# A tuned encoder kernel: one root per row tile and products between transposes at the start, and the last projection's first two chunks taken seven eighths ahead

## The chip, the core and the metric

The kernel runs on one core of one Trainium2 chip. The metric is the device time of one execution, in microseconds (us); lower is better. The core has five engines that run their own instruction streams and wait for each other on semaphores: TensorE (PE, with its weight loads shown apart as PEld), VectorE (DVE), ScalarE (ACT), GpSimd (POOL) and SyncE (SP), which here issues all transfers.

## The reference

One step of one encoder layer on 2048 prompt frames and 32 sample frames of width 1024. What matters here is the start and the end of it:

```
def project(x, norm_g, w_in, q_norm_g, k_norm_g):
    z = rms_norm(x, norm_g) @ w_in          # 1024 -> 3328 columns, eight parts
    ...                                     # sb_q, sb_k, sb_v, gate | win_q, win_k, win_v, gate
def combine(x, sb_o, sb_gate, win_o, win_gate, w_out):
    mixed = jnp.concatenate([sb_o.reshape(B, T, SB_WIDTH) * jax.nn.silu(sb_gate),
                             win_o.reshape(B, T, WIN_WIDTH) * jax.nn.silu(win_gate)], axis=-1)
    return x + mixed @ w_out
```

Between them stand stick-breaking attention (8 heads of 64, causal) and window attention (8 heads, 2 key heads, ALiBi, sinks). `rms_norm` multiplies a row by the inverse root of its mean square and by a gain. Everything is float32; each product is made of three, of a rounded high part and a residual low part (`hi*hi + hi*lo + lo*hi`).

## The kernel before

The frames lie in four blocks of 512 rows (`x[0]` to `x[3]`); a block is four row tiles of 128. The first part (`window_part`) does this for each block, and each engine's order is written out by hand:

- ACT squares each row tile and sums it (`square_row`, L329). POOL makes the inverse root (`scale_of`: an add, L280, and a power, L282), for the four row tiles of a block at once. DVE scales each row tile (`scale_row`, L477).
- PE transposes the scaled rows, one of eight column tiles at a time (`turn_x`, four transposes, L605), into one of three banks `xt`. ACT rounds the result into `XH` (`x_hi`, L335), DVE takes the residual into `XL` (`x_lo`, L482), which frees the bank. The 32 sample rows go the same way (L511, L657, L517, L394, L522) and are columns 512 to 543 of block 0.
- A weight chunk of 128 columns is loaded to `w_raw`, rounded by ACT (L71) and its residual taken by POOL (L76), two sets in turn. A take is one output piece: eight atoms of three products each (L104 to L106), one per column tile. Takes 0 and 1 are both halves (272 columns each) of block 0 and the sample with weight set 0; take 2 is the first with set 1. ACT empties the bank after a take (`empty_v`, `empty`).

In the old order all eight tiles of block 0 and the sample are transposed first, then takes 0 and 1 follow whole, and the transposes of block 1 stand between the atoms of takes 2 and 3.

The last part (`stick_breaking_stage`) runs the attention in slots and fills TensorE's stream with pieces of the gate and output projections at numbered slots (`FILL_SPAN`). The output projection of block 3 has eight chunks of 128 columns; each is eight atoms in the order `MIX_ORDER`, so that the atom of the last head pair is the last. A chunk's bank is copied by ACT (`out_copy`, L1993), turned back to rows by four transposes (`flow_rows`, L2166), added to the input by DVE and stored. For the last head pair: SP stores the attention output, loads it and its gate (`load_m`, L1834), POOL multiplies them (`gate_o`, L1937), ACT rounds (L2004) and DVE takes the residual (L2073); only then can the eighth atom run. The weights of a chunk are rounded by ACT (L1388) and POOL (L1392), two chunks ahead, at the slot after the one that chunk's forerunner begins in.

## Time and profile before

| | |
|---|---|
| time, median of 3 runs | 1467.86 us (1462.98 to 1469.8) |
| the profiled execution's own time | 1469.21 us |
| its span, first to last instruction | 1467.3 us, so 1.9 us lie around it |
| mean granted TensorE clock | 0.986 |
| busy | PE 1373.0 us (94%), DVE 1039.4, ACT 892.3, POOL 582.9 |
| first and last of 40 slices of the span | PE 5 and 8 tenths busy; nearly all others 9 |

TensorE is busy nearly everywhere, so the stretches where it is not stand out in the page's slices: the first and the last.

### The profile page before, as it was taken

What the parts mean: (1) busy time and instruction counts of PE and PEld (TensorE: products, weight loads), DVE (VectorE), ACT (ScalarE), POOL (GpSimd) and SP (SyncE); (2) the same over time, 40 slices, a digit from 0 to 9 for tenths busy, and PEclk for the clock granted to TensorE, in tenths of its full rate; (3) what the DMA queues carried; (4) which work ended last, traced back from release to release, by engine and by line L of the source; (5) the groups of instructions that cost most, each with busy time, mean ns of one, the idle gap of its engine ahead of it and who ended that gap; (6) DMA issues with size and microseconds to landing.
All of it is one profiled execution on the core that took longest, in us unless ns stands there. A gap on an engine that the chain in (4) does not pass through costs nothing.

```text
span 1467.3 us, 23505 instructions
## 1 busy us (share of the span) xinstructions
PE 1373.0 (94%) x7794; PEld 1164.0 (79%) x7794; DVE 1039.4 (71%) x1467; ACT 892.3 (61%) x1927; POOL 582.9 (40%) x481
## 2 busy tenths in 40 slices
PE   5999888999999999998989999999999999999978
PEld 4887776888888888898868998778887777777767
DVE  4766665677687675454777778888788898888921
ACT  6743333555555456335767777777777877877821
POOL 2120000211102102234576564766656776565732
PEclk9999999999999999999999999999999999999999
DMA  7125556555555546597878866665755654445533
GB/s 276 38 101 217 224 198 195 152 144 159 164 156 149 161 138 163 160 280 199 228 224 228 244 170 171 201 181 174 220 152 169 197 180 120 119 130 152 175 119 108
DMA packets 267534, 254.37 MB, mean 173 GB/s; under 512 B 22448, under 2 KB 198184, under 8 KB 266648
## 3 DMA queue, kind: packets, MB, share of 16 engines
q1 hardware_dynamic: 267416, 252.88, 58.1%
q8 instruction: 64, 1.05, 0.3%
q14 instruction: 54, 0.44, 0.1%
HBM read 165.84 MB, written 87.16 MB: 172 GB/s over the span
## 4 chain that ended last, share of the span: by engine, by line
PE 40%; issue 6%; POOL 4%; ACT 3%; DVE 2%; DMA 2%; SPq 1%; POOLq 0%; ACTq 0%; DVEq 0%
PE bank L2151 6%; PE c_turn L2118 6%; PE bank L2152 6%; PE bank L2153 6%; PE c_o L2131 4%; PE c_score L2106 4%; PE c_score L2107 3%; PE c_o L2132 3%; POOL c_weight L1930 2%; ACT cache_k_rows L1959 1%; PE bank L2166 1%; DMA gateT<-c_part 1%; ACT f_keep L1956 1%; ACT c_w_hi L1967 1%; POOL c_o_in L1937 1%
## 5 line engine op out<-in xcount | busy, mean ns | idle before, releaser
L1930 POOL TENSOR_TENSOR c_weight<-cache_k_rows,f_kept 128x512 f32<-128x512 f32 (+2 forms) x320 | 306.3, 985 | 72.7 <-PE c_turn L2118 65.6
L104 PE MATMUL bank<-XH,w_w_hi 128*128 128x512 f32 (+1 forms) x736 | 278.1, 378 | 1.9 <-DVE XL L522 1.9
L2039 DVE TENSOR_TENSOR_SCAN f_kept<-f_keep,f_kept,c_score 128x513 f32<-128x513 f32 x192 | 245.3, 1277 | 38.4 <-ACT cache_k_rows L1959 31.8
L106 PE MATMUL bank<-XH,w_w_lo 128*128 128x512 f32 (+1 forms) x736 | 259.7, 353 | 0.0
L105 PE MATMUL bank<-XL,w_w_hi 128*128 128x512 f32 (+1 forms) x736 | 258.8, 352 | 0.0
L1967 ACT ACTIVATE c_w_hi<-c_turn 128x512 fp32r<-128x512 f32 (+1 forms) x320 | 171.7, 537 | 102.9 <-PE c_turn L2118 99.5
L2047 DVE TENSOR_TENSOR c_w_lo<-c_turn,c_w_hi 128x512 fp32r<-128x512 f32 (+1 forms) x320 | 191.5, 598 | 59.0 <-ACT c_w_hi L1967 56.0
L1959 ACT ACTIVATE cache_k_rows<-c_score 128x512 f32<-128x512 f32 (+2 forms) x320 | 173.3, 542 | 39.1 <-POOL c_weight L1930 38.9
L1956 ACT ACTIVATE f_keep<-c_score 128x512 f32<-128x512 f32 (+2 forms) x320 | 171.3, 535 | 9.5 <-PE c_score L2109 6.1
L2118 PE MATMUL c_turn<-ident,c_weight 128*128 128x128 f32 x1088 | 172.8, 274 | 4.3 <-POOL c_weight L1930 3.2
L2118 PEld LDWEIGHTS c_turn<-ident,c_weight 128*128 128x128 f32 x1088 | 133.9, 141 | 36.7 <-POOL c_weight L1930 6.8
L104 PEld LDWEIGHTS bank<-XH,w_w_hi 128*128 128x128 f32 x736 | 141.3, 192 | 20.2 <-issue 2.6
L2106 PE MATMUL c_score<-f_k,f_q 128*128 128x512 f32 (+2 forms) x320 | 142.4, 445 | 13.9 <-DVE f_kept L2039 11.9
L105 PEld LDWEIGHTS bank<-XL,w_w_hi 128*128 128x128 f32 x736 | 141.4, 192 | 17.4 <-issue 3.9
L106 PEld LDWEIGHTS bank<-XH,w_w_lo 128*128 128x128 f32 x736 | 140.5, 191 | 18.5
L76 POOL TENSOR_TENSOR w_w_lo<-w_w_raw,w_w_hi 128x1024 fp32r<-128x1024 f32 x18 | 43.3, 2408 | 265.4 <-ACT w_w_hi L71 265.4
L2131 PE MATMUL c_o<-c_w_hi,f_v 128*128 128x512 f32 (+1 forms) x320 | 118.9, 372 | 17.9 <-issue 17.4
L2039 DVE TENSOR_TENSOR_SCAN f_kept<-f_keep,c_score 128x128 f32<-128x128 f32 (+3 forms) x128 | 104.5, 817 | 32.3 <-ACT cache_k_rows L1959 26.4
L2107 PE MATMUL c_score<-f_k,f_q 128*128 128x512 f32 (+2 forms) x320 | 117.7, 368 | 0.0
L2132 PE MATMUL c_o<-c_w_lo,f_v 128*128 128x512 f32 (+1 forms) x320 | 117.5, 367 | 0.0
L490 DVE RECIPROCAL a_root<-a_root 128x512 f32<-128x512 f32 (+1 forms) x25 | 68.8, 2750 | 37.3 <-ACT a_root L349 37.3
L1392 POOL TENSOR_TENSOR w_w_lo<-w_w_raw,w_w_hi 128x1024 fp32r<-128x1024 f32 x23 | 55.4, 2407 | 93.7 <-ACT w_w_hi L1388 93.7
(257 smaller groups left out, 2949.2 us busy)
## 6 DMA issues: line engine op xcount, KB each, us to landing
f_k<-k_parts SPq DMA_DIRECT2D x80, 256.0 KB, 4.2
f_v<-v_parts SPq DMA_DIRECT2D x80, 256.0 KB, 2.8
w_w_raw<-in_w_in SPq DMA_DIRECT2D x35, 512.0 KB, 4.6
f_q<-q_parts SPq DMA_DIRECT2D x64, 256.0 KB, 5.1
v_parts<-b_vpart SPq DMA_DIRECT2D x16, 512.0 KB, 3.5
c_gate_in<-gateT SPq DMA_DIRECT2D x32, 256.0 KB, 3.6
c_o_in<-oT SPq DMA_DIRECT2D x32, 256.0 KB, 4.3
f_w_raw<-in_w_out SPq DMA_DIRECT2D x16, 512.0 KB, 4.2
```

Of the source, the lines that this page charges most:

```text
L104: pe.matmul(out, w.hi[n][:, dt, :], xh, start=(dt == 0), stop=False)
L105: pe.matmul(out, w.hi[n][:, dt, :], xl, start=False, stop=False)
L106: last = pe.matmul(out, w.lo[n][:, dt, :], xh, start=False, stop=(dt == DT - 1))
L1930: pool.tensor_tensor(weight[:, u.number % 2, j, 0:n], take[:, j, 0:n], kept[:, j, 1:n + 1], ALU.mult).then_inc(weighted, 1)
L1956: act.activation(keep[:, c % 2, 0:n], score[c % 2][:, 0:n], ACT.Sigmoid, scale=-SCALE)\
L1959: act.activation(take[:, j, 0:n], score[c % 2][:, 0:n], ACT.Sigmoid, scale=SCALE)\
L1967: act.activation(w_hi[n][:, cols], turn_ps[c % 2][:, cols], ACT.Copy).then_inc(hi_ready, 1)
L2039: dve.tensor_tensor_scan(kept[:, j, down], keep[:, c % 2, down], score[c % 2][:, 0:1].to_broadcast([P, n]), above, ALU.mult, ALU.bypass).t ...
L2047: dve.tensor_tensor(w_lo[n][:, cols], turn_ps[c % 2][:, cols], f32(w_hi[n][:, cols]), ALU.subtract).then_inc(lo_ready, 1)
L2106: pe.matmul(out, flow.q[u.e][:, 0, P * j:P * j + P], keys, start=True, stop=False)
L2118: last = pe.transpose(turn_ps[c % 2][:, j * P:(j + 1) * P], weight[:, u.number % 2, j, n * P:(n + 1) * P], s.ident[:])
L2131: pe.matmul(o_ps[:, cols], v, w_hi[n][:, cols], start=(u.diagonal and n == 0), stop=False)
```

## The change

In the first block POOL makes the root of each row tile by itself (also for block 1), and PE puts atoms of takes 0 and 1 between the transposes of block 0, with the sample's columns after the third tile. The second weight chunk gets a place of its own (`raw_1`, in a buffer not yet used), so its load is issued behind the first one's, ahead of `x[1]`. ACT's squares of block 1 stand behind the eight `x_hi` of block 0 and no longer between them, and DVE's orders follow. The transposes of block 1 move from takes 2 and 3 to takes 3 and 4, those of block 2 with them.

At the end, the first seven atoms of the output chunks 0 and 1 of block 3 stand at slots 323 and 326, both eighth atoms at 327. The last gate is loaded ahead on SP (slot 320), and the last product of output and gate is made by DVE, not POOL. The rest of the phase begins at slot 328.

```diff
-def load_weights(sp, s, w, c, col):
+def load_weights(sp, s, w, c, col, behind=None):
-    sp.wait_ge(w.lo_ready, c + w.before)
+    sp.wait_ge(w.lo_ready, (c if behind is None else behind) + w.before)
...
-        load_weights(sp, s, w, 0, COL_WV)
+        sp.dma_start(w.raw[:], s.w_in[:, :, COL_WV:COL_WV + P]).then_inc(w.raw_in, 16)
+        sp.dma_start(raw_1, s.w_in[:, :, COL_WQ:COL_WQ + P]).then_inc(raw_1_in, 16)
         for t in range(1, NSB):
             sp.dma_start(x[t], x_sb[t]).then_inc(x_in[t], 16)
-        load_weights(sp, s, w, 1, COL_WQ)
-        load_weights(sp, s, w, 2, COL_WQ + P)
+        load_weights(sp, s, w, 2, COL_WQ + P, behind=1)
...
+        def scale_of(t, j):
+            col = slice(j, j + 1)
+            pool.wait_ge(x_squared, QB * t + j + 1)
+            pool.tensor_tensor(rstd[:, t, col], ssq[:, t, col], eps_row[:, 0:1], ALU.add).then_inc(rstd_step, 1)
+            pool.wait_ge(rstd_step, QB * t + j + 1 + (t > 0))
+            pool.tensor_tensor(rstd[:, t, col], rstd[:, t, col], minus_half[:, 0:1], ALU.pow).then_inc(rstd_ready, 1)
...
-        for dt in range(DT):
+        for dt in range(3):
             turn_x(0, dt)
+        atom(0, 0)
...
-        take(0)
-        take(1)
-        turn_x(1, 0)
...
+        for dt in range(3, DT):
+            atom(0, dt - 2)
+            turn_x(0, dt)
+            if dt >= 5:
+                atom(1, dt - 5)
+        for dt in (6, 7):
+            atom(0, dt)
+            atom(1, dt - 3)
+        for dt in range(5, DT):
+            atom(1, dt)
+
+        take(2)
...
-FILL_SPAN = {0: (-24, 2), 1: (2, 92), 2: (92, 192), 3: (192, 318), 4: (326, 350)}
+FILL_SPAN = {0: (-24, 2), 1: (2, 92), 2: (92, 192), 3: (192, 318), 4: (328, 350)}
+LAST_OUTS, LAST_ATOMS = (323, 326), 327
...
+    last = [p for p in pieces if p.phase == NSB and p.kind == OUT][:2]
+    for p, slot in zip(last, LAST_OUTS):
+        p.slots = [slot] * (DT - 1) + [LAST_ATOMS]
...
+            def last_gate():
+                sp.wait_ge(m_lo_ready, LAST_M - 1)
+                sp.dma_start(gate_in[LAST_M % 2][:, 0:SB], s.gateT[MIX_ORDER[-1], :, T - SB:T])\
+                  .then_inc(m_in[LAST_M % 2], 16)
...
                 for n in m_steps(c, M_MULT):
-                    gate_o(n)
+                    if n < LAST_M:
+                        gate_o(n)
...
+                if c == M_STEPS[LAST_M] + M_MULT:
+                    dve.wait_ge(m_in[LAST_M % 2], m_loaded(LAST_M))
+                    dve.tensor_tensor(o_in[LAST_M % 2][:, 0:SB], o_in[LAST_M % 2][:, 0:SB], gate_in[LAST_M % 2][:, 0:SB],
+                                      ALU.mult).then_inc(gated, 1)
```

Where the code's order moves, the built programs show it. GpSimd near its beginning, before (`rstd` holds the roots of a block, `rstd_s` those of the sample, `w_w_lo0` and `w_w_lo1` are the weight residuals of the two sets):

```order
L280 TENSOR_TENSOR rstd<-ssq,eps_row 128x4
L282 TENSOR_TENSOR rstd<-rstd,minus_half 128x4
L305 TENSOR_TENSOR rstd_s<-ssq_s,eps_row 32x1
L307 TENSOR_TENSOR rstd_s<-rstd_s,minus_half 32x1
L76 TENSOR_TENSOR w_w_lo0<-w_w_raw,w_w_hi0 128x1024
L280 TENSOR_TENSOR rstd<-ssq,eps_row 128x4
L282 TENSOR_TENSOR rstd<-rstd,minus_half 128x4
L76 TENSOR_TENSOR w_w_lo1<-w_w_raw,w_w_hi1 128x1024
```

and the change, from the last root of block 0 on (three more pairs of 128x1 stand ahead of it):

```order
L283 TENSOR_TENSOR rstd<-ssq,eps_row 128x1
L285 TENSOR_TENSOR rstd<-rstd,minus_half 128x1
L315 TENSOR_TENSOR rstd_s<-ssq_s,eps_row 32x1
L317 TENSOR_TENSOR rstd_s<-rstd_s,minus_half 32x1
L76 TENSOR_TENSOR w_w_lo0<-w_w_raw,w_w_hi0 128x1024
L320 TENSOR_TENSOR w_w_lo1<-cache_k_rows,w_w_hi1 128x1024
L283 TENSOR_TENSOR rstd<-ssq,eps_row 128x1
L285 TENSOR_TENSOR rstd<-rstd,minus_half 128x1
```

Four pairs of 128x1 took the place of one of 128x4, and the second residual moved ahead of block 1's roots.

TensorE at its beginning, before (`xt0` to `xt2` are the three transpose banks, `bank0` is take 0):

```order
L605 MATMUL xt1<-ident,x_early 128x128 x4
L605 MATMUL xt2<-ident,x_early 128x128 x4
L605 MATMUL xt0<-ident,x_early 128x128 x4
L657 MATMUL xt1<-ident,a_vraw 128x32 x8
L104 MATMUL bank0<-XH0,w_w_hi0 128x272
L105 MATMUL bank0<-XL0,w_w_hi0 128x272
L106 MATMUL bank0<-XH0,w_w_lo0 128x272
L104 MATMUL bank0<-XH0,w_w_hi0 128x272
```

and the change, from the third tile on:

```order
L625 MATMUL xt1<-ident,x_early 128x128 x4
L104 MATMUL bank0<-XH0,w_w_hi0 128x272
L105 MATMUL bank0<-XL0,w_w_hi0 128x272
L106 MATMUL bank0<-XH0,w_w_lo0 128x272
L678 MATMUL xt2<-ident,a_vraw 128x32 x8
L104 MATMUL bank0<-XH0,w_w_hi0 128x272
L105 MATMUL bank0<-XL0,w_w_hi0 128x272
L106 MATMUL bank0<-XH0,w_w_lo0 128x272
L625 MATMUL xt0<-ident,x_early 128x128 x4
```

The products no longer stand behind all transposes, but each behind the tile after the one that it needs.

ScalarE at the end of the program, before (`c_o_sum1` is the last head's output, `f_hi` the rounded operand, `w_w_hi1` and `f_w_hi2` weight chunks, `bank2` output chunk 0, `bank0` chunk 1):

```order
L1972 ACTIVATE c_o_sum1<-c_o 64x512
L2004 ACTIVATE f_hi<-c_o_in1 128x512
L1388 ACTIVATE w_w_hi1<-f_w_raw1 128x1024
L1993 ACTIVATE c_part0<-bank2 128x512
L1388 ACTIVATE f_w_hi2<-w_w_raw 128x1024
L1993 ACTIVATE c_part1<-bank0 128x512
```

and the change:

```order
L2014 ACTIVATE c_o_sum1<-c_o 64x512
L1419 ACTIVATE w_w_hi1<-f_w_raw1 128x1024
L2046 ACTIVATE f_hi<-c_o_in1 128x512
L1419 ACTIVATE f_w_hi2<-w_w_raw 128x1024
L2035 ACTIVATE c_part0<-bank2 128x512
L2035 ACTIVATE c_part1<-bank0 128x512
```

One weight rounding moved ahead of the last operand, and the next one now stands ahead of the copy of chunk 0. On TensorE the 24 products of chunk 1 stood behind all 24 of chunk 0; now its first 21 stand between product 21 and product 22 of chunk 0, and the transposes of chunk 0 come 24 products sooner, right behind the last product of chunk 1's eighth atom.

## Rows read from the trace of the kernel before

**Rows 1.** Timeline, 0 to 60 us: start, length, engine, line, operation, count [idle before].

```profile
5.16 0.19 ACT L329 ACTIVATION_READ_ACCUMULATOR cache_k_rows<-x_early 128x1 f32 x1
...
9.38 0.19 ACT L329 ACTIVATION_READ_ACCUMULATOR cache_k_rows<-x_early 128x1 f32 x1
...
9.93 1.03 POOL L282 TENSOR_TENSOR rstd<-rstd,minus_half 128x4 f32<-128x4 f32 x1
...
10.99 4.83 DVE L477 TENSOR_SCALAR x_early<-x_early,rstd 128x1024 f32<-128x1024 f32 x4 [9.63 <-POOL rstd L282]
...
11.19 1.25 POOL L307 TENSOR_TENSOR rstd_s<-rstd_s,minus_half 32x1 f32<-32x1 f32 x1
...
12.16 2.45 POOL L76 TENSOR_TENSOR w_w_lo<-w_w_raw,w_w_hi 128x1024 fp32r<-128x1024 f32 x1
...
15.87 1.78 PEld L605 LDWEIGHTS xt<-ident,x_early 128*128 128x128 f32 x9 [0.48 <-DVE x_early L477]
...
17.26 2.31 DVE L482 SCALAR_TENSOR_TENSOR XL<-xt,gcol,XH 128x512 fp32r<-128x512 f32 x3 [0.78 <-ACT XH L335]
```

**Rows 2.** Line L477 by itself, 0 to 60 us: length in ns, min/median/max.

```profile
L477 DVE TENSOR_SCALAR x_early<-x_early,rstd x12: 741/746/2852, 11.0 to 46.5; 128x1024 f32<-128x1024 f32 x12
```

**Rows 3.** Timeline, 24 to 36 us.

```profile
30.71 0.40 ACT L362 ACTIVATE a_vraw<-bank 128x272 f32<-128x272 f32 x1 [1.77 <-PE bank L106]
...
32.62 0.39 PE L104 MATMUL bank<-XH,w_w_hi 128*128 128x272 f32 x1 [1.95 <-DVE XL L522]
...
35.62 0.48 PEld L605 LDWEIGHTS xt<-ident,x_early 128*128 128x128 f32 x4
...
35.93 0.40 ACT L362 ACTIVATE a_vraw<-bank 128x272 f32<-128x272 f32 x1 [2.60 <-PE bank L106]
```

**Rows 4.** Stretches of the opening: busy us (instructions) of PE to POOL, clock, DMA.

```profile
16.00:20.00 4.00, 3.99 (x18) 3.59 (x19) 2.74 (x5) 2.85 (x5) 0.00 (x0) 1.00 1.03 410
...
22.00:24.00 2.00, 0.68 (x5) 0.44 (x5) 1.06 (x2) 2.00 (x5) 0.00 (x0) 1.00 1.02 408
24.00:25.00 1.00, 1.00 (x9) 0.94 (x9) 0.22 (x1) 1.00 (x4) 0.00 (x0) 0.57 1.04 414
...
31.00:32.00 1.00, 0.00 (x0) 0.00 (x0) 1.00 (x1) 1.00 (x3) 0.69 (x1) 1.00 0.00 0
```

**Rows 5.** Timelines of ACT and of PE, 26 to 130 us.

```profile
41.88 0.69 ACT L335 ACTIVATE XH<-xt,gcol 128x512 fp32r<-128x512 f32 x1
...
61.56 0.28 PE L613 MATMUL xt<-ident,a_vraw 128*32 128x128 f32 x1 [0.17 <-DVE XL L482]
```

**Rows 6.** Timeline of PE, 1380 us to the end.

```profile
1406.51 0.40 PE L2151 MATMUL bank<-f_hi,f_w_hi 128*128 128x512 f32 x1
...
1417.71 0.80 PE L2151 MATMUL bank<-f_hi,f_w_hi 128*128 128x512 f32 x1 [6.24 <-DVE f_lo L2073]
...
1426.73 0.60 PE L2166 MATMUL bank<-ident,c_part 128*128 128x128 f32 x4
```

**Rows 7.** Stretch 1418 to 1420 us, columns as in rows 4.

```profile
1418.00:1420.00 2.00, 2.00 (x5) 1.55 (x6) 0.00 (x0) 0.60 (x2) 2.00 (x1) 0.50 0.03 8
```

**Rows 8.** Timelines of SP, POOL and DVE, 1375 us to the end.

```profile
1411.67 0.34 SPq L1834 DMA_DIRECT2D c_gate_in<-gateT  x1
1412.06 0.43 SPq L1834 DMA_DIRECT2D c_o_in<-oT  x1
...
1415.01 1.26 POOL L1937 TENSOR_TENSOR c_o_in<-c_o_in,c_gate_in 128x512 f32<-128x512 f32 x1 [15.08 <-DMA c_o_in<-oT]
...
1416.97 0.69 DVE L2073 TENSOR_TENSOR f_lo<-c_o_in,f_hi 128x512 fp32r<-128x512 f32 x1 [8.95 <-ACT f_hi L2004]
```

**Rows 9.** Timelines of ACT and PE at the very end.

```profile
1419.90 1.05 ACT L1388 ACTIVATE f_w_hi<-w_w_raw 128x1024 fp32r<-128x1024 f32 x1
...
1462.37 0.60 ACT L1993 ACTIVATE c_part<-bank 128x512 f32<-128x512 f32 x1 [5.31 <-PE bank L2153]
...
1463.11 0.63 PE L2166 MATMUL bank<-ident,c_part 128*128 128x128 f32 x4 [0.34 <-ACT c_part L1993]
```

More of the change, by code:

```diff
@@ L136, in v_take @@
     return TAKES.index((0, k))
-TURNS = [("gain", 0), ("gain", 1)] + [("x", dt) for dt in range(DT)] + [("sample", 0)]
-TURNS += [("x", e) for e in range(DT, 3 * DT)] + [("v", 0), ("v", 1)]
+TURNS = [("gain", 0), ("gain", 1)] + [("x", dt) for dt in range(3)] + [("sample", 0)]
+TURNS += [("x", e) for e in range(3, 3 * DT)] + [("v", 0), ("v", 1)]
 TURNS += [("x", e) for e in range(3 * DT, 4 * DT)] + [("v", 2), ("v", 3), ("v", 4)]
@@ L302, in _ @@
                            pattern=[[-1, P]], channel_multiplier=1).then_inc(consts, 1)
-        scale_of(0)
+        for j in range(QB):
+            scale_of(0, j)
         pool.wait_ge(xs_squared, 1)
         pool.tensor_tensor(rstd_s[:], ssq_s[:], eps_row[0:NS, 0:1], ALU.add).then_inc(rstd_step, 1)
-        pool.wait_ge(rstd_step, 2)
+        pool.wait_ge(rstd_step, QB + 1)
         pool.tensor_tensor(rstd_s[:], rstd_s[:], minus_half[0:NS, 0:1], ALU.pow).then_inc(xs_rstd, 1)
         split_weights_lo(pool, w, 0, 0)
-        scale_of(1)
-        split_weights_lo(pool, w, 1, 1)
-        scale_of(2)
-        scale_of(3)
+        pool.wait_ge(w.hi_ready, 2)
+        pool.tensor_tensor(w.lo[1][:], raw_1, f32(w.hi[1][:]), ALU.subtract).then_inc(w.lo_ready, 1)
+        for j in range(QB):
+            scale_of(1, j)
+        scales_of(2)
+        scales_of(3)
         vpart_lo(0)
@@ L389, in _ @@
             x_hi(0, dt)
+        act.wait_ge(xs_step, XS_OUT)
+        act.activation(s.XH[0][:, :, SB:], xs_t, ACT.Copy).then_inc(xs_hi, 1)
+        x_hi(0, 4)
+        act.wait_ge(raw_1_in, 16)
+        act.activation(w.hi[1][:], raw_1, ACT.Copy).then_inc(w.hi_ready, 1)
+        for dt in range(5, DT):
+            x_hi(0, dt)
         for j in range(QB):
             square_row(1, j)
-            x_hi(0, 4 + j)
-        act.wait_ge(xs_step, XS_OUT)
-        act.activation(s.XH[0][:, :, SB:], xs_t, ACT.Copy).then_inc(xs_hi, 1)
-        split_weights_hi(act, w, 1, 1, group_ready, 0)
         empty_v(0)
         square_row(2, 0)
+        empty_v(1)
         square_row(2, 1)
-        empty_v(1)
+        empty(0)
         x_hi(1, 0)
@@ L431, in _ @@
         act.wait_ge(xs_step, XS_LOW)
+        act.wait_ge(w.lo_ready, 2)
         rows(0)
@@ L518, in _ @@
                           gcol[:].unsqueeze(2).to_broadcast([P, DT, NS]), ALU.mult).then_inc(xs_step, 1)
+        x_lo(0, 3)
+        dve.wait_ge(xs_hi, 1)
+        dve.tensor_tensor(s.XL[0][:, :, SB:], xs_t, f32(s.XH[0][:, :, SB:]), ALU.subtract).then_inc(xs_step, 1)
+        for dt in range(4, DT):
+            x_lo(0, dt)
         for j in range(QB):
             scale_row(1, j)
-        dve.wait_ge(xs_hi, 1)
-        dve.tensor_tensor(s.XL[0][:, :, SB:], xs_t, f32(s.XH[0][:, :, SB:]), ALU.subtract).then_inc(xs_step, 1)
         x_lo(1, 0)
@@ L650, in _ @@
         pe.transpose(xt[1][:, 0:2], qkrow, s.ident[0:2, 0:2]).then_inc(gain_turned, 1)
-        for dt in range(DT):
+        for dt in range(3):
             turn_x(0, dt)
+        atom(0, 0)
         r = TURNS.index(("sample", 0))
@@ L659, in _ @@
         last.then_inc(xs_turned, 1)
-        take(0)
-        take(1)
-        turn_x(1, 0)
-        for dt in range(DT):
-            atom(2, dt)
-            if dt in (2, 5, 7):
-                turn_x(1, 1 + (2, 5, 7).index(dt))
+        for dt in range(3, DT):
[6 more added lines that the diff above has]
+            atom(1, dt - 3)
+        for dt in range(5, DT):
+            atom(1, dt)
+        take(2)
         for dt in range(DT):
@@ L1336, in flow_pieces @@
         p.slots = [SLOT_0] * p.atoms
+    last = [p for p in pieces if p.phase == NSB and p.kind == OUT][:2]
+    for p, slot in zip(last, LAST_OUTS):
+        p.slots = [slot] * (DT - 1) + [LAST_ATOMS]
     for phase, (lo, hi) in FILL_SPAN.items():
-        mine = [p for p in pieces[EARLY:] if p.phase == phase]
+        mine = [p for p in pieces[EARLY:] if p.phase == phase and p not in last]
         total, done = sum(p.cost * p.atoms for p in mine), 0.0
@@ L1825, in load_m @@
                 d = MIX_ORDER[j]
-                after(sp, m_lo_ready, n - 1)
+                if n < LAST_M:
+                    after(sp, m_lo_ready, n - 1)
                 if j == 0:
```

38 lines of the change are left out of this document (23 added, 15 removed).

## The prediction

> **What bounds the kernel now.** I read the page first: TensorE is busy for 94% of the span, and of the 40 slices only the first and the last are clearly short. So I read the timeline of both ends, engine by engine, and the clock by stretches.
>
> *The opening.* The sums of the four row tiles of block 0 are there at 5.35 us (the first) to 9.57 us (the last). One root for all four ends at 10.96 us. The four scalings then take 4.83 us [rows 1]. They should take 3.0, as the median of a scaling is 0.75 us; one took 2.85 [rows 2], and it stood beside POOL's weight residual, 12.16 to 14.61 us [rows 1]. The first low part (`x_lo`) begins at 17.26 us. TensorE starts take 1 only at 32.62 us, behind the sample's low part [rows 3], and block 1's transposes at 35.62 us. From there to 61.56 us no wait of PE is shown [rows 5]: a lead won before 35 us counts if ScalarE and VectorE can follow. ScalarE waits for the takes by 1.77 and 2.60 us [rows 3].
>
> *The clock there.* From 16 to 20 us the rows print 1.00, yet nine identity loads took 1.78 us, 0.20 each; four at 35.62 us took 0.48, or 0.12 each [rows 1, 3, 4]. I go by the durations: 1.2 GHz in that stretch, and 2.4 at some point behind it, for which I take 20.6 us. At about 24.1 us the level falls (0.57 over 24 to 25 us), behind two microseconds in which PE worked for 0.68, and it is 2.4 GHz again by 31 us [rows 4].
>
> *The end.* After the last attention product PE runs 21 products of chunk 0 from 1406.51 us, 4.8 us at 0.228 each. Then it waits 6.24 us for the last head pair's low part, until 1417.71 us [rows 6]. Behind this wait the clock is at 1.2 GHz (0.50, a product every 0.43 us) [rows 7]; the 27 products up to the transposes at 1426.73 us [rows 6] take 9.02 us, where 27 of 0.228 would take 6.2. From 1426.73 us on the end is PE-paced, chunk by chunk, and the change leaves that part as it is.
>
> **The end, step by step.** PE now has 42 products to do instead of 21: 1406.51 + 42 x 0.228 = 1416.1 us. Their weights are ready: chunk 1 was split long before, in phase 3.
>
> The operand comes sooner. Its load needs no gate load ahead of it on SP: issue at 1411.67 instead of 1412.06 us, 0.39 earlier. POOL's product of 1.26 us becomes one of DVE. There is no such product on DVE; its residual of the same shape, also from two tiles in SBUF, takes 0.69 [rows 8], which I take; above, POOL's own 1.26 bounds it, below nothing shorter is at hand. DVE has nothing queued ahead, and behind it only that residual. So the low part ends 0.39 + 0.57 = 0.96 us sooner, and PE goes on at 1416.75 us, after 0.65 us idle. Bounds: 1416.1 (the 42 products end last, if the load lands sooner without 256 KB ahead of it) and 1417.1 (it lands when it did).
>
> A gap of 0.65 us instead of 6.24 leaves the clock where it is, I take it. The three last products of chunk 0 end 0.95 us later. ScalarE now has a weight rounding (1.05 us) ahead of the copy of chunk 0 (0.60), and PE follows 0.14 behind the copy [rows 9]: transposes at 1416.75 + 0.95 + 1.05 + 0.60 + 0.14 = 1419.5 us, against 1426.73. That includes a new wait of PE of 1.3 us, since chunk 1's eighth atom covers only the start of it. Both roundings' other users are late by nothing: chunk 2's weights are rounded and split from 1407.4 us, under the 42 products. The weight load that SP may now issue behind the operand's is 512 KB on the same queue, behind it. Gain at the end: **7.2 us**, between 6.8 and 7.8.
>
> **The opening, step by step.** *Roots.* A root costs 0.28 to the power's start and 1.03 for it, 1.3 us. The power of the sample, beside two scalings, took 1.25 [rows 1], so 1.55 is the upper bound. The four sums are 1.3 to 1.7 us apart, so roots end at 6.7, 8.0, 9.3 and 10.95 us: the last no sooner than before, but three scalings are done by then. The fourth ends at 11.75 us, and the first tile is transposed by 12.3 instead of 16.4 us.
>
> *What takes half of that back.* The sample's scaling stands next on DVE. Its root ends at 12.4 us, and POOL's residual of 12.16 to 14.61 us is in its way, as it was in the way of the long scaling [rows 1, 2]. It ends at 15.2, and the first low part begins at 15.25 us instead of 17.26: 2.0 us of 4.1 are left.
>
> *The tiles.* From here I follow each instruction to the later of its operand and its engine, with transposes of 0.85 us a tile (0.36 at the higher level), an atom of 0.7 (0.38), `x_hi` 0.6, `x_lo` 0.67. First atom 16.0, the sample's transposes 16.75 to 17.65, fourth low part 20.6, fifth `x_hi` at 20.85, weight rounding 21.4 to 22.4, eighth `x_hi` 25.35, its low part 26.05. I let the level rise at 20.6 us as before and stay, since PE has over three quarters of that time in work. Take 1 ends at **28.05 us**, before at 35.6. The second weight residual (22.45 to 24.9 us) is in time, since its load no longer waits for the first residual; `x[1]` lands 1.3 us later (512 KB at 400 GB/s), but ScalarE asks for it only at 25.4.
>
> *ScalarE.* So PE could lead by 7.5 us. But ScalarE now has the four squares of block 1 behind the tiles: 25.4 to 30.15 us. Before, they stood between the tiles, and the waits of 1.77 and 2.60 us came behind them, on the way to the `x_hi` of 41.88 us [rows 3, 5]. Now ScalarE waits for nothing in my chain, and this `x_hi` comes at 38.0. Block 1's fourth root ends at 31.9 and its last scaling at 32.65 us; PE idles for it by 0.75, and again by 1.2, 1.1 and 2.2 us for the scalings and low parts of block 2. The V transposes of 61.56 us come at 57.45. Lead: **4.1 us**. All that follows waits for earlier work, not for a moment, so I carry it whole.
>
> *A rule against it.* The root beside two scalings took 1.25 us and the others 1.01 to 1.03 [rows 1]: an increase of 0.24, which I keep as the bound above. The Trainium skill says more (SBUF — State Buffer, section Who interferes with whom): a DVE instruction in a two-port mode, as `tensor_scalar` can have, and a GpSimd instruction block each other for the whole instruction. By that rule each of three roots of block 1 would wait for a 0.7 us scaling, ScalarE would be held by about 1 us, and the opening would give 3.1 instead of 4.1 us.
>
> **Sum.** 1469.21 - 7.2 - 4.1 = 1457.9 us for the profiled execution. The median of the runs shown is 1.35 us (0.09%) lower than that execution, so I forecast 1467.86 - 11.3 = **1456.5 us**, 0.77% faster. About 0.5%, 7.3 us, is what a measurement of this kernel can tell from no change.
>
> **Rivals.**
> - *PE's lead is kept whole.* If squares and x_hi interleave better than in my chain, the opening gives 7.5 us; sum 14.7, 1453 us. For it: PE's own work from 35.62 to 61.56 has no gap. Against: ScalarE's queue is full from 12 to 45 us. Chance 0.10.
> - *The opening gives almost nothing.* Roots of 1.55 us, scalings behind POOL, and PE's four new gaps add up to 3 us more: 0 to 1.5 left, sum 7.2 to 8.7, 1460 us. For it: the 2.85 us scaling [rows 2]. Against: after 24.9 us POOL has only small work. Chance 0.17.
> - *The end's clock falls all the same.* The gaps of 0.65 and 1.3 us with 1.4 us of work between are enough; the 2.9 us stay, the end gives 4.3; sum 8.4, 1459.5 us. Against: the gap of 1.95 us at 32.62 left it high [rows 3, 4]. Chance 0.09.
> - *Slower: TensorE stays at 1.2 GHz in the opening.* Atoms scattered between waits could leave the level where it starts. Work of 25.9 us (35.62 to 61.56) takes twice as long if all of it is low. PE would wait 3.4 us of that anyway (7.5 less 4.1), so the whole of it gives 1456.5 + 22.5 = 1479 us, and it decides from 14.7 us of that work run low, where the 11.3 us won are gone. Against: before, the level was high by 24 us on transposes alone. Chance 0.04. The Trainium skill (TensorE: Matmul & The Clock Gate, section What's actually happening) says that the throttled state is the default and activity releases it; the trace agrees in both stretches of 1.2 GHz, as 24 to 31 us and 1418 us came behind little or no work.
>
> **How the numbers follow.** The forecast, opening 2.5 to 5.5 us and end 6.8 to 7.8, has 0.60: its own range is 1454.5 to 1458.5 us. Faster by over 0.5% are it, the first and the third rival and half of the second: together 0.87, of which I take off 0.08 for the spread of runs: 0.79. Within 0.5%: 0.17. Slower: 0.04. The range takes in the rivals up to 1460 and the spread of the runs shown (1462.98 to 1469.8, some 3 us to either side): 1451 to 1463 us.
>
> **What would show it.** In the opening: the first low part at about 15.2 us right behind POOL's residual; take 1 done near 28 us; the two ScalarE waits of 1.77 and 2.60 us gone; the last V transposes of this part near 57.5 us. At the end: no wait of 6 us, a product every 0.23 us throughout, PE idle 0.5 to 1 us and then about 1.3 us ahead of chunk 0's transposes, and from those to the last instruction the same time as before, 40.6 us. Wrong would be: a granted clock of 0.5 behind 25 us, roots far longer than 1.3 us, or an operand that lands later than 1414.9 us less the opening's lead.

## The result, and the profile after

| | kernel before | changed |
|---|---|---|
| median, first set of runs | 1467.52 us (8 runs, 1462.98 to 1469.8) | 1457.70 us (8 runs, 1454.72 to 1460.78) |
| median, second set of runs | 1468.24 us (11 runs) | 1457.56 us (4 runs, 1453.82 to 1461.54) |
| profiled execution, its span | 1469.21, 1467.3 us | 1454.72, 1452.9 us |
| mean granted clock in it | 0.986 | 0.992 |

The ratio is 0.9936, with an interval of 0.9919 to 0.9952, and 0.9932 (0.9909 to 0.9954) in the second set of runs: 9.4 and 10.0 us faster. The forecast was 1456.5 us. The profiled execution of the changed kernel is the fastest of its eight runs; against that of before it is 14.5 us shorter, and 5 us of this belong to neither end of the program, as is shown below.

*The opening of the changed kernel*, rows of its timeline (start, length, engine, line, operation, count, idle before). They answer to [rows 1, 3, 5].

```profile
5.65 0.56 POOL L285 TENSOR_TENSOR rstd<-rstd,minus_half 128x1 f32<-128x1 f32 x1
...
9.50 1.06 ACT L341 ACTIVATE cache_k_rows<-x_early 128x1024 f32<-128x1024 f32 x1 [0.56 <-DMA x_early<-in_x_prompt]
...
11.58 0.75 DVE L494 TENSOR_SCALAR x_early<-x_early,rstd 128x1024 f32<-128x1024 f32 x1 [0.96 <-POOL rstd L285]
13.03 0.74 DVE L528 TENSOR_SCALAR a_vraw<-a_vraw,rstd_s 32x1024 f32<-32x1024 f32 x1 [0.69 <-POOL rstd_s L317]
...
13.25 2.75 POOL L76 TENSOR_TENSOR w_w_lo<-w_w_raw,w_w_hi 128x1024 fp32r<-128x1024 f32 x1 [0.25 <-ACT w_w_hi L399]
13.87 2.21 DVE L499 SCALAR_TENSOR_TENSOR XL<-xt,gcol,XH 128x512 fp32r<-128x512 f32 x3
...
16.05 0.59 PE L104 MATMUL bank<-XH,w_w_hi 128*128 128x272 f32 x1 [1.48 <-POOL w_w_lo L76]
...
23.64 0.43 PE L106 MATMUL bank<-XH,w_w_lo 128*128 128x272 f32 x1
23.86 0.37 PE L104 MATMUL bank<-XH,w_w_hi 128*128 128x272 f32 x1
...
26.16 0.69 ACT L347 ACTIVATE XH<-xt,gcol 128x512 fp32r<-128x512 f32 x1 [0.51 <-PE xt L625]
...
30.28 0.78 DVE L494 TENSOR_SCALAR x_early<-x_early,rstd 128x1024 f32<-128x1024 f32 x1 [0.72 <-POOL rstd L285]
...
30.59 0.87 POOL L285 TENSOR_TENSOR rstd<-rstd,minus_half 128x1 f32<-128x1 f32 x1
...
52.88 1.84 DVE L507 RECIPROCAL a_root<-a_root 128x272 f32<-128x272 f32 x1
...
55.53 0.75 DVE L499 SCALAR_TENSOR_TENSOR XL<-xt,gcol,XH 128x512 fp32r<-128x512 f32 x1
...
56.33 0.66 PE L625 MATMUL xt<-ident,x_early 128*128 128x128 f32 x4 [1.96 <-DVE XL L499]
...
58.97 0.28 PE L633 MATMUL xt<-ident,a_vraw 128*32 128x128 f32 x1 [0.16 <-DVE XL L499]
```

The last scaling of block 0 and the sample's begin ahead of POOL's weight residual (13.25 us) and take 0.75 and 0.74 us; before, one of four took 2.85 beside it [rows 1, 2]. The first product then waits for that residual until 16.05 us. Products behind one another start 0.21 to 0.23 us apart up to the one behind the row at 23.86, and 0.12 to 0.13 apart after it: here, near 23.9 us, the clock goes from 1.2 to 2.4 GHz. The V transposes that stood at 61.56 us [rows 5] stand at 58.97.

*The end*, from the last attention product that waits for its weights (the mark; 1405.94 us before, 1398.40 here) to chunk 0's transposes. This is called the stretch of the end below. The rows answer to [rows 6, 8, 9], and the two windows behind them to [rows 7].

```profile
1398.20 0.50 SPq L1853 DMA_DIRECT2D c_gate_in<-gateT  x1
...
1404.65 0.34 SPq L1873 DMA_DIRECT2D c_o_in<-oT  x1
...
1407.38 0.69 DVE L2130 TENSOR_TENSOR c_o_in<-c_o_in,c_gate_in 128x512 f32<-128x512 f32 x1 [6.90 <-DMA c_o_in<-oT]
...
1398.40 0.50 PE L2177 MATMUL c_o<-c_w_hi,f_v 128*128 128x512 f32 x1 [0.34 <-DVE c_w_lo L2089]
...
1409.51 0.50 PE L2197 MATMUL bank<-f_hi,f_w_hi 128*128 128x512 f32 x1 [0.82 <-DVE f_lo L2115]
...
1410.52 1.06 ACT L1419 ACTIVATE f_w_hi<-w_w_raw 128x1024 fp32r<-128x1024 f32 x1 [1.78 <-PE bank L2199]
...
1412.34 0.63 PE L2212 MATMUL bank<-ident,c_part 128*128 128x128 f32 x4 [1.16 <-ACT c_part L2035]
```

Windows of the same kernel: busy time of PE, PEld, DVE, ACT, POOL, then the granted clock.

```profile
1409.00:1413.00 4.00, 2.32 (x11) 1.74 (x12) 0.46 (x1) 2.46 (x4) 1.35 (x1) 1.00 0.01 2
1413.00:1450.00 37.00, 36.02 (x172) 29.53 (x170) 5.44 (x8) 7.08 (x10) 10.59 (x5) 1.00 0.39 114
```

The wait of 6.24 us is one of 0.82, the new wait behind the weight rounding is 1.16, and the clock stays at 2.4 GHz. The stretch takes 13.94 us where it took 20.79. (On the page of before, the old wait lies in the 39th of the 40 slices, with 7 tenths, and not in the last.)

### The profile page after: what moved, and what is told of

It reads as the page before. It is cut to its first block, busy times and chain, and to the rows that moved or that the text cites. A ratio compares the mean times of both kernels' runs of the same rounds, so it can differ in the third digit from the quotient of the medians.

```text
span 1452.9 us, 23519 instructions
## 1 busy us (share of the span) xinstructions
PE 1369.1 (94%) x7794; PEld 1160.2 (80%) x7794; DVE 1035.2 (71%) x1468; ACT 892.6 (61%) x1927; POOL 586.1 (40%) x492
## 4 chain that ended last, share of the span: by engine, by line
PE 40%; issue 6%; POOL 3%; ACT 3%; DVE 2%; DMA 2%; SPq 2%; POOLq 0%; ACTq 0%; DVEq 0%
PE c_turn L2164 6%; PE bank L2197 6%; PE bank L2198 6%; PE bank L2199 6%; PE c_o L2177 4%; PE c_score L2152 4%; PE c_score L2153 3%; PE c_o L2178 3%; POOL c_weight L1971 2%; ACT cache_k_rows L2001 1%; PE bank L2212 1%; DMA gateT<-c_part 1%; DVE f_kept L2081 1%; ACT f_keep L1998 1%; ACT c_w_hi L2009 1%
## 5 line engine op out<-in xcount | busy, mean ns | idle before, releaser
L104 PEld LDWEIGHTS bank<-XH,w_w_hi 128*128 128x128 f32 x736 | 140.6, 191 | 20.6 <-issue 2.6
```

What stands on the lines that cost most here:

```text
L104: pe.matmul(out, w.hi[n][:, dt, :], xh, start=(dt == 0), stop=False)
```

## The experiments

Fourteen executions were profiled, two of them of before (`before`, `before_again`) and two of the changed kernel (`changed`, `after_again`). Since each profile shows every stage, one table serves all that follows: where block 0's fourth square starts (it waits for the last row tile to land), where DVE's first reciprocal starts, where the V transposes stand, how long the middle takes (from that reciprocal to DVE's last head sum, near 1400 us; between the V transposes and the products of the end no edit here touches it), how many microseconds of the middle the clock was at 1.2 GHz, and the stretch of the end just defined. All in us. The V transposes lie 13 to 14 us inside the middle, so a gain there and one in the middle must not be added up.

| kernel | opening, end | 4th square | 1st reciprocal | V transposes | middle | low clock in it | end stretch |
|---|---|---|---|---|---|---|---|
| before | old, old | 8.42 | 48.22 | 61.56 | 1359.1 | 27 | 20.79 |
| before_again | old, old | 10.01 | 51.33 | 64.67 | 1358.6 | 31 | 19.44 |
| operand_only | old, part | 8.99 | 50.29 | 63.63 | 1354.5 | 20 | 19.20 |
| products_only | old, part | 8.97 | 50.29 | 63.63 | 1355.0 | 20 | 15.04 |
| busy_wait | old, filled | 9.69 | 52.24 | 65.59 | 1353.6 | 27 | 19.20 |
| end_only | old, new | 10.14 | 51.19 | 64.53 | 1353.9 | 24 | 13.91 |
| opening_only | new, old | 10.27 | 45.87 | 60.36 | 1356.2 | 24 | 19.32 |
| changed | new, new | 9.50 | 45.58 | 58.97 | 1354.2 | 24 | 13.94 |
| after_again | new, new | 10.04 | 46.05 | 60.04 | 1359.6 | 34 | 14.89 |
| second_weights_later | new, new | 10.34 | 45.93 | 60.42 | 1352.3 | 17 | 14.70 |
| copy_first | new, new + copy | 10.11 | 45.50 | 59.86 | 1358.6 | 34 | 12.87 |
| one_root | one root, new | 9.37 | 50.70 | 65.11 | 1358.4 | 38 | 15.12 |
| warm_tensor | new + idle work, new | 9.57 | 43.18 | 56.58 | 1348.4 | 17 | 13.36 |
| warm_and_copy | new + both | 9.20 | 43.70 | 58.35 | 1352.7 | 24 | 12.19 |

**The two halves apart.** `opening_only` is the kernel before with the edits to `window_part`, `end_only` the one with the edits to the last part.

> The opening's part of the change alone, the end as before. Theory (the two parts add up, and the opening is worth what its last V transposes show, 58.97 us against 61.56): 2.6 us faster, a ratio near 0.998, with those V transposes near 59.0 us and the wait of about 6.2 us at the end unchanged. Rival 1 (the lead that grew in the middle of the profiled execution is the change's own): over 5 us faster. Rival 2 (a later wait gives the lead back): no difference at the first chunk of the end beyond 1 us.

> The end's part of the change alone, the opening as before. Theory: from the first of the last projection's products ahead to chunk 0's transposes 13.4 us instead of 20.2, so 6.9 us faster, a ratio near 0.995, granted clock 1.00 throughout the end. Rival (the end gains only with the opening's lead in front of it): under 4 us faster.

Measured: `opening_only` 1462.47 us against 1469.15 (ratio 0.9956, 0.9943 to 0.9968), 6.5 us faster; `end_only` 1462.86 us (0.9958, 0.9944 to 0.9971), 6.2 us faster. The end is as expected: 13.34 us from the first product ahead to chunk 0's transposes (13.91 in the stretch), whatever stands ahead. The opening is not. Its V transposes stand at 60.36 us, later than expected, and yet the time fell by more than 2.6. Two things were therefore asked: whether the 61.56 us of before is typical, and what the middle does.

**Both kernels once more**, nothing edited.

> The kernel before, once more, for a second look at its own opening and middle. Theory (the landing of x[0] varies from execution to execution and carries the opening with it; the low-clock stretches of the middle come and go): the fourth square of block 0 starts between 8.4 and 10.2 us, the first reciprocal between 48.2 and 51.2 us and in step with it, and the middle (first reciprocal to last head sum, 1359.1 us in the first look) differs by up to 5 us with the number of low stretches. Rival (both are fixed for a kernel): fourth square at 8.4, first reciprocal at 48.2, low stretches again at 481, 669, 741 and 758 us.

> The changed kernel once more, on the chip that runs its variants. Theory: end 13.4 us from the first product of the last projection to chunk 0's transposes, first reciprocal at 45.6 to 46 us, and low stretches in the middle other than in the first look (215, 734, 751 us). Rival (fixed): the same stretches. Time 9 to 14 us under the kernel before.

Measured: 1470.44 us for the one run of before, 1457.56 for the changed kernel. First the second execution of before, the fourth square and the V transposes of the opening, and the mark, the operand's first use and chunk 0's transposes of the end:

```profile
10.01 1.06 ACT L329 ACTIVATE cache_k_rows<-x_early 128x1024 f32<-128x1024 f32 x1 [0.84 <-DMA x_early<-in_x_prompt]
...
64.67 0.28 PE L613 MATMUL xt<-ident,a_vraw 128*32 128x128 f32 x1 [0.17 <-DVE XL L482]
...
1408.57 0.50 PE L2131 MATMUL c_o<-c_w_hi,f_v 128*128 128x512 f32 x1 [0.36 <-DVE c_w_lo L2047]
...
1420.18 0.79 PE L2151 MATMUL bank<-f_hi,f_w_hi 128*128 128x512 f32 x1 [6.09 <-DVE f_lo L2073]
...
1428.01 0.60 PE L2166 MATMUL bank<-ident,c_part 128*128 128x128 f32 x4
```

The same program opens 3.1 us later than in its first execution; its last row tile lands 1.6 us later, which is half of it. Of six executions with the old opening the first one is the earliest: V transposes at 61.56 to 65.59 us, mean 63.9. Five with the new opening (without `one_root` and the idle work) stand at 58.97 to 60.42, mean 59.9. So the opening gives **4.0 us** there, and 2.6 only against the luckiest execution. At the first reciprocal the same means are 50.6 and 45.8 us, 4.8 apart. The 0.8 us between the two are lost to the clock: in four of the five it falls to 1.2 GHz at 55.6 to 58.0 us, right ahead of the V transposes, which then follow the reciprocal by 14.0 to 14.5 us, and by 13.3 to 13.4 in `changed` and in all six with the old opening, where no such fall stands there.

The end varies too: behind the wait the 27 products up to the transposes took 9.02 us in the first execution [rows 6], 7.83 here and 8.00 in `opening_only`, because the clock was low for a shorter part of them. The stretch is 19.3 to 20.8 us in three executions with the old end (mean 19.85) and 13.4 to 15.1 in six with the new one (mean 14.3): **5.5 us**. What varies in the new one is the store of the attention output, which the load behind it waits for. In the second execution of the changed kernel (its first row: the four V transposes right ahead of the one in the table, which took 0.60 us in the first execution):

```profile
59.19 1.05 PE L636 MATMUL xt<-ident,a_vraw 128*128 128x128 f32 x4
...
1406.53 0.52 SPq L1858 DMA_DIRECT2D oT<-c_o_sum  x1
1411.52 0.34 SPq L1873 DMA_DIRECT2D c_o_in<-oT  x1
...
1416.35 0.50 PE L2197 MATMUL bank<-f_hi,f_w_hi 128*128 128x512 f32 x1 [1.77 <-DVE f_lo L2115]
...
1419.17 0.63 PE L2212 MATMUL bank<-ident,c_part 128*128 128x128 f32 x4 [1.17 <-ACT c_part L2035]
```

From the store's issue to the load's it took 4.99 us, in the first execution 4.01 (1400.64 to 1404.65), and PE waited 1.77 us where it had waited 0.82.

*The middle* differs by 11 us between executions of programs that are the same there. The two with 17 us of low clock took 1348.4 and 1352.3 us, the four with 31 us and more 1358.4 to 1359.6. Two stretches of before, and the same of `second_weights_later` (which runs 1 to 7 us ahead there), show it:

```profile
470.00:490.00 20.00, 18.10 (x110) 16.52 (x110) 10.99 (x23) 7.42 (x20) 3.20 (x2) 0.91 0.69 190
...
730.00:770.00 40.00, 33.89 (x165) 27.50 (x164) 30.23 (x40) 26.84 (x58) 26.49 (x22) 0.91 0.81 236
```

```profile
470.00:490.00 20.00, 18.68 (x120) 16.71 (x119) 11.61 (x25) 9.50 (x28) 2.59 (x2) 1.00 0.70 189
...
730.00:770.00 40.00, 32.74 (x178) 27.00 (x177) 34.23 (x43) 30.33 (x64) 30.40 (x25) 1.00 0.75 221
```

At 0.91 a stretch of 40 us holds some 7 us at the lower level (twice 0.09 of 40). The low clock is not all of it: `before` and `busy_wait` have 27 us of it each and differ by 5.5 us in the middle, and near 919 us ScalarE waits 1.75 us for an operand made from a load in `before` and not at all in `before_again`, with no low clock near.

Nor does all of it change from execution to execution: `before_again` has its low stretches where `before` has them, 3 us later (485, 673, 744 and 761 us) and one more at 1174, and a middle only 0.5 us shorter, so for these two the rival was nearer than the theory. The two of the changed kernel differ as the theory said (24 and 34 us of low clock, 5.4 us in the middle). The mean of the middle is 1355.8 us over the six executions with the old opening and 1356.2 over the five with the new one: no difference between the kernels shows in it. That is where the 5 us of the first pair of profiles stand, and why the time of a single run says less than a mark in its trace.

**The load ahead of x[1].** The fourth square came 1.1 us later in the first execution of the changed kernel than in that of before; the new load was suspected.

```diff
-        sp.dma_start(raw_1, s.w_in[:, :, COL_WQ:COL_WQ + P]).then_inc(raw_1_in, 16)
         for t in range(1, NSB):
             sp.dma_start(x[t], x_sb[t]).then_inc(x_in[t], 16)
+            if t == 1:
+                sp.dma_start(raw_1, s.w_in[:, :, COL_WQ:COL_WQ + P]).then_inc(raw_1_in, 16)
```

> The changed kernel with the second chunk's weight load issued behind the load of x[1] instead of ahead of it. Theory (the load ahead delays x[0], whose last row tile landed at 9.5 instead of 8.4 us): the fourth row sum is there near 9.6 us again instead of 10.7, and the last V transposes come about 1 us sooner, near 58 us; total 1 us faster than the changed kernel, or 10.4 us (ratio 0.993) against the kernel before. Rival 1 (TensorE's low clock up to 24 us paces the tiles, not the landing): fourth sum at 9.6 but V transposes still within 0.4 us of 59.0. Rival 2 (the landing itself varies from execution to execution): the fourth sum stays near 10.7 us.

Measured: 1454.08 us (ratio 0.9909, 0.9893 to 0.9924).

```profile
10.34 1.06 ACT L342 ACTIVATE cache_k_rows<-x_early 128x1024 f32<-128x1024 f32 x1 [1.04 <-DMA x_early<-in_x_prompt]
...
60.42 0.42 PE L634 MATMUL xt<-ident,a_vraw 128*32 128x128 f32 x1
```

The suspicion falls: the square comes at 10.34 us without that load ahead, and the V transposes no sooner. The landing varies by itself, as the second rival had it. Some tenths can't be excluded: the square starts at 9.7 us in the mean of the seven executions with the load ahead and at 9.5 in the seven without. The good time goes with a middle that had 17 us of low clock in the profiled execution.

**One root for all four.**

```diff
-        for j in range(QB):
-            scale_of(0, j)
+        scales_of(0)
...
-        for j in range(QB):
-            scale_of(1, j)
+        scales_of(1)
```

> The changed kernel with one root for all four row sums of block 0, and one for block 1, as before; everything else as changed. Theory (the single roots let three of four scalings run ahead, but the first product waits for GpSimd's weight residual at 16.05 us in any case): the scalings end 2.5 to 3 us later, near 15 us, the first three transposed tiles with them, and the V transposes of 58.97 us come 1 to 2.5 us later; total 1 to 2.5 us slower than the changed kernel. Rival 1 (roots give nothing, since the residual is what TensorE waits for): within 0.4 us of 58.97. Rival 2 (they carry the whole opening): 2.6 us or more later.

Measured: 1465.20 us (ratio 0.9969, 0.9956 to 0.9981).

```profile
12.08 4.83 DVE L492 TENSOR_SCALAR x_early<-x_early,rstd 128x1024 f32<-128x1024 f32 x4 [10.72 <-POOL rstd L291]
...
13.21 2.48 POOL L76 TENSOR_TENSOR w_w_lo<-w_w_raw,w_w_hi 128x1024 fp32r<-128x1024 f32 x1
...
19.24 0.57 PE L104 MATMUL bank<-XH,w_w_hi 128*128 128x272 f32 x1
...
65.11 0.27 PE L631 MATMUL xt<-ident,a_vraw 128*32 128x128 f32 x1
```

The four scalings take 4.83 us again, to the hundredth as before [rows 1], with POOL's residual in their way. The first product comes 3.2 us later than in the changed kernel, the first reciprocal at 50.70 us, where it is 50.6 with the old opening, and the V transposes stand 5.2 us later than the mean of the five, 1.2 later than with the old opening (the clock falls ahead of them here too, at 60.9 us). The second rival holds: without the single roots the rest of the opening's edit gives nothing. What the single roots give without the rest was not tried.

**Idle work for the clock in the opening.**

```diff
+        def idle_turns(n):
+            for _ in range(n):
+                pe.transpose(sums[1][:, 0:P], s.ident[:], s.ident[:])
         pe.wait_ge(consts, 7)
+        idle_turns(32)
         pe.wait_ge(gain_in, 5 * 16)
...
+                if t == dt == 0 and j in (1, 2):
+                    idle_turns(5)
...
+        idle_turns(6)
         atom(0, 0)
```

> The changed kernel with 48 transposes of the identity into an unused bank in the gaps of TensorE up to 16 us (32 ahead of the gain's transposes, 10 between the first row tiles, 6 ahead of the first product); their output is read by nobody. Theory (TensorE at 1.2 GHz paces tiles 3 to 7 of the opening until 23.9 us): the level is high by 17 us, products come every 0.13 us from there, the eighth high part ends near 24 us instead of 26.9, and the first reciprocal comes 1.5 to 3 us earlier, near 43.5 us; total 1.5 to 3 us faster than the changed kernel. Rival 1 (ScalarE paces the opening): eighth high part within 0.7 us of 26.2, no gain. Rival 2 (the level waits for something other than TensorE's work): products at 0.23 us until past 20 us all the same.

Measured: 1452.12 us (ratio 0.9898, 0.9881 to 0.9915), 5.4 us under the changed kernel in the same set of runs.

```profile
2.16 6.67 PE L671 MATMUL a_sums<-ident 128*128 128x128 f32 x32 [2.16 <-POOL ident L308]
...
16.13 0.39 PE L104 MATMUL bank<-XH,w_w_hi 128*128 128x272 f32 x1 [0.18 <-POOL w_w_lo L76]
...
43.18 1.85 DVE L507 RECIPROCAL a_root<-a_root 128x272 f32<-128x272 f32 x1 [0.31 <-ACT a_root L361]
...
56.58 0.28 PE L635 MATMUL xt<-ident,a_vraw 128*32 128x128 f32 x1 [0.17 <-DVE XL L499]
```

The first product starts no sooner, but at 2.4 GHz (0.39 us, not 0.59). The eighth high part ends at 24.4 us, and the first reciprocal comes 2.3 to 2.9 us earlier than in the five (45.5 to 46.05). So TensorE's low clock paced the changed opening up to 23.9 us, and the theory holds. The V transposes come 3.4 us earlier than the mean of the five, since here, as in `changed` alone of the five, no low clock stands ahead of them. The 2 us of the median beyond that are not explained: the profiled execution is the fastest of the six (1447.03 us), and its middle of 1348.4 us says nothing of the others.

**The end's two parts.** `products_only` has the new `FILL_SPAN`, `LAST_OUTS` and slots alone, `operand_only` the gate load ahead and the product on DVE alone.

> The kernel before with one part of the end alone: 42 products ahead of the last head pair's operand instead of 21. The operand still waits for its gate and is multiplied on GpSimd. Counted from the last attention product that waits for its weights (1405.94 us in the first look at the kernel before) to chunk 0's transposes: 20.8 and 19.4 us in two looks before, 13.9 and 14.9 with the whole change. Theory (the products fill the wait and the clock so never falls; the operand's 0.96 us are a small extra): about 14.9 us, TensorE waits for the operand 1.5 to 2 us, granted clock 1.00. Rival (the operand's shorter way carries the gain): over 17 us, with the clock at 0.50 in the end.

> The kernel before with the other part of the end alone: gate load ahead, product on VectorE, but 21 products ahead of the operand as before. Theory: the wait of 6.1 to 6.2 us falls by about 1 us to 5.2, the clock falls to 0.50 behind it all the same, and the stretch to chunk 0's transposes is 18.4 to 19.9 us instead of 19.4 to 20.8: 1 us won of the 6 to 7. Rival (a wait of 5.2 us is short enough for the clock to stay): under 17 us, granted clock 1.00.

Measured: 1463.66 us (ratio 0.9977, 0.9963 to 0.9991) and 1468.73 us (1.0006, 0.9988 to 1.0023). `products_only`, the mark, the operand's first use and the transposes; then `operand_only`, the last two of these and a window of it:

```profile
1403.86 0.50 PE L2135 MATMUL c_o<-c_w_hi,f_v 128*128 128x512 f32 x1 [0.34 <-DVE c_w_lo L2051]
...
1416.08 0.50 PE L2155 MATMUL bank<-f_hi,f_w_hi 128*128 128x512 f32 x1 [1.94 <-DVE f_lo L2077]
...
1418.90 0.63 PE L2170 MATMUL bank<-ident,c_part 128*128 128x128 f32 x4 [1.17 <-ACT c_part L1997]
```

```profile
1413.97 0.80 PE L2166 MATMUL bank<-f_hi,f_w_hi 128*128 128x512 f32 x1 [5.03 <-DVE f_lo L2084]
...
1422.61 0.60 PE L2181 MATMUL bank<-ident,c_part 128*128 128x128 f32 x4
```

```profile
1412.00:1419.00 7.00, 5.03 (x12) 3.98 (x13) 1.22 (x2) 3.12 (x4) 4.09 (x2) 0.52 0.17 50
```

The products ahead bring the stretch to 15.04 us, 4.8 of the 5.5; the sooner operand alone to 19.20, 0.65, and the clock falls at a wait of 5.03 us too. Both are as the theory had it, from one execution each.

**The clock's share at the end.** The wait of the kernel before is filled with products that nobody reads.

```diff
+                    if p.b == NSB - 1 and nth == DT - 1:
+                        pe.wait_ge(take_ready, SB_SLOTS)
+                        pe.wait_ge(scanned, SB_SLOTS)
+                        for _ in range(26):
+                            pe.matmul(score[0][:, 0:SB], flow.q[0][:, 0, 0:P], flow.k[0][:, 0:SB], start=True, stop=True)
                     pe.wait_ge(m_lo_ready, DT * p.b + nth + 1)
```

> The kernel before, end and opening as before, with 26 products of 128x512 into a free bank in the 6.2 us wait for the last operand; nobody reads them. Nothing useful is done sooner, so any gain is the clock's. Theory (the clock's fall behind the wait costs 2.9 us): granted clock 1.00, the 27 products behind the wait take 6.2 us instead of 7.8 to 9.0, chunk 0's transposes 1.5 to 2.9 us earlier, 17.9 us from the last attention product. Rival (the clock falls whatever fills the wait, or costs nothing): 19.4 to 20.8 us as before.

Measured: 1465.87 us (ratio 0.9991, 0.9974 to 1.0008), no difference that shows.

```profile
1409.79 6.24 PE L2153 MATMUL c_score<-f_k,f_q 128*128 128x512 f32 x26
...
1417.38 0.50 PE L2156 MATMUL bank<-f_hi,f_w_hi 128*128 128x512 f32 x1 [1.35 <-DVE f_lo L2073]
...
1423.62 0.60 PE L2171 MATMUL bank<-ident,c_part 128*128 128x128 f32 x4
```

The clock stayed high, and the 27 products took 6.24 us, not 7.8 to 9.0: the mechanism holds, worth 1.6 to 2.8. But the stretch is 19.20 us, and no gain shows in the time, since the operand came 13.0 us behind the mark and not 11.3 to 11.8; its store took 4.7 us (issue to the next load's) against 3.05 to 3.62 in the three executions with the old end. One execution can't say whether the idle products have to do with that: with the products ahead, where TensorE is busy as well, the same store took 3.4 to 5.2 us.

**The copies ahead of the weight rounding**, and the best of both.

```diff
+                early = [p for p in ended(c) if p.kind == OUT] if c == LAST_ATOMS else []
+                for p in early:
+                    out_copy(p)
                 for j in splits(c):
                     split_w_hi(j)
```

> The changed kernel with ScalarE's copies of chunks 0 and 1 ahead of the weight rounding that now stands before them. Theory (TensorE's wait of 1.16 us ahead of chunk 0's transposes is that rounding, and all behind it is TensorE's own work): the wait falls to about 0.1 us, the transposes come 12.3 us behind the first product instead of 13.4, 1.0 us faster in all. Rival (the rounding is needed at once, so the wait moves to the product that uses its weights): same end.

Measured: 1458.10 us (ratio 0.9932, 0.9914 to 0.9950).

```profile
1414.82 1.29 ACT L2035 ACTIVATE c_part<-bank 128x512 f32<-128x512 f32 x2 [1.78 <-PE bank L2202]
...
1415.56 0.63 PE L2215 MATMUL bank<-ident,c_part 128*128 128x128 f32 x4
```

The wait of 1.16 us ahead of the transposes is gone, and the stretch is 12.87 us with an operand as late as in the first execution (a wait of 0.84): 1.07 us shorter, as expected, and from the transposes to the last instruction it is 40.6 us as in the changed kernel, so the wait has not moved. In the time it doesn't show; the middle of the profiled execution took 1358.6 us.

> The changed kernel with both additions that gained: idle transposes on TensorE in the opening, and the copies of chunks 0 and 1 ahead of the weight rounding at the end. Theory: first reciprocal near 43.2 us, 12.9 us at the end instead of 13.9; 3.5 us faster than the changed kernel, near 1453 us, 14 us under the kernel before. Rival (the earlier clock level is paid back in later low stretches, so that only the end's 1 us stays): 1456 to 1457 us.

Measured: 1448.38 us (6 runs, 1444.28 to 1454.90), ratio 0.9873 (0.9852 to 0.9894): 18.6 us faster than before by the ratio, some 9 better than the change alone, where 3.5 were expected. It is the fastest kernel of the study. Its marks (first reciprocal 43.70 us, end 12.19 us) account for 2.1 us each, and the rest is not explained by this one execution.

## Why the prediction was right

**The sum** of 11.3 us (7.2 and 4.1) stands against 9.4 and 10.0 measured. By the marks it is 5.5 for the end and 4.0 or 4.8 for the opening (V transposes or first reciprocal). Both mechanisms were right; the end was mis-sized, and the size of the opening was partly luck. The time of 1457.70 us lies in the forecast's own range of 1454.5 to 1458.5, while the end lies outside of its 6.8 to 7.8.

**The end, 7.2 us (6.8 to 7.8).** Held: 42 products without a gap; PE idle by 0.82 us where 0.65 were forecast; DVE's product 0.69 us, no gate ahead of the operand; a wait of 1.16 us behind ScalarE's rounding where 1.3 were; the clock high; and from the transposes to the last instruction 40.6 us, as before. Against the first execution of before it gave 6.85 us. The term that was mis-sized is the clock's 2.9: the 27 products cost 9.02 us in that execution alone, 7.83 and 8.00 in two others. So the bound of 6.8 was too tight, since it was drawn from one execution. The range also lacked the store of the attention output, which took 3.05 to 5.20 us over all fourteen and moves PE's wait between 0.2 and 2.0 where the products stand ahead.

**The opening, 4.1 us.** At the V transposes 4.0 in the mean, but two errors cancel in that. The new V transposes stand at 59.9 us in the mean and not at 57.45, 2.5 later; and those of before stand at 63.9 and not at 61.56, 2.4 later, since the one execution that the forecast started from was the earliest of six.
- *Roots* were cheaper than 1.3 us: the power of one column took 0.56 us, not 1.03. So the sample's scaling began just ahead of POOL's residual, and "what takes half of that back" did not happen; the first low part came at 13.87 us, not 15.25. Nothing came of it: the first product waited for that residual, which ended at 16.0 us and not at 14.61. That 16.0 was also forecast for the first product, behind the low part, is luck.
- *The clock* was let rise at 20.6 us and stay, and rose at 23.9. The eighth `x_hi` ended at 26.85 us and not at 25.35, take 1's last product began at 29.54 us, where take 1 was to be over at 28.05, and the V transposes of that execution stand at 58.97 us and not at 57.45. Nor did the level stay: a granted clock of 0.5 behind 25 us, which was named as a sign of being wrong, came in four of the five, at 55.6 to 58.0 us, and cost 0.6 to 1.2 us there. `warm_tensor` shows what the low level of the opening costs: 2.3 to 2.9 us at the first reciprocal.
- *What holds PE's lead back*: the ScalarE waits of 1.77 and 2.60 us are gone, as forecast. The `x_hi` of 41.88 us came at 39.24, not 38.0. PE's four waits for scalings and low parts up to the V transposes are 0.35, 0.49, 1.96 and 0.16 us, 3.0 in all and not 5.25. The longest is VectorE's and not ScalarE's: the low part at 55.53 us stands on VectorE behind a reciprocal of 1.84 us (52.88) and what follows it, and ScalarE itself waits 2.44 us for VectorE there.

**The rule against it.** In block 1 the third and fourth power, begun beside a scaling, took 0.87 and 0.88 us, the first two 0.55 and 0.56, an increase of 0.32. When the third began (30.59 us), the scaling beside it (30.28 to 31.06) had 0.47 us to go, so less than the rest of the scaling was added, and far less than a whole one of 0.75. The Trainium skill (SBUF — State Buffer, section Who interferes with whom) would have the engine that issues second blocked for the whole instruction of the other. For a scaling beside the long residual the rows agree (2.85 us, and 4.83 for four in `one_root`); for the short power 0.32 of the 0.47 us were added. What this cost at the V transposes was not measured by itself.

**The rivals.** PE's lead was not kept whole. The opening did give something. The end's clock did not fall in any of the nine executions with the products ahead. The slower case, a TensorE at 1.2 GHz through the opening, was there for 3 us more than forecast and once more ahead of the V transposes, far from the 14.7 that would have decided.

**What stays open.** `opening_only` was 6.5 us faster (4.7 to 8.4 by its interval), where its opening shows 3.5 us at the V transposes and 4.7 at the first reciprocal against the means of the old one, and its end nothing of note. Its middle in the one execution is some 2.7 us shorter than in the two of before, though not than the mean of all six. Whether an earlier start moves the low stretches of the middle in most executions, or this was chance, is not settled. The two halves add up to 12.7 us, more than the 9.4 and 10.0 of the whole, but at the lower ends of their intervals to 9.0.

## What to carry to other kernels

Judge an edit by a mark in the trace behind the stage that it changes, and over several executions of both kernels: here one execution of before was 2.4 us better in the opening and 0.9 worse at the end than the mean, and the untouched middle differed by up to 11 us. Watch the clock ahead of the mark too: a fall right ahead of it took 0.6 to 1.2 us from the gain that it showed. A wait of TensorE cost twice here where it was 5.0 to 6.2 us long, once itself and once in the products behind it at half the clock. Useful work moved into the wait won both parts; work that nobody reads kept the clock up, which paid in the opening and brought no time at the end. And where one engine's long instruction stands in the way of another's short ones, see first that the short ones get their inputs before it begins: here the reordering of the opening gave nothing without that.
